# The first expert block of a mixture-of-experts stage takes its rows by a selection product on TensorE instead of a gather

### What is the reference?

```python
def hierarchical_moe(h, w_group, b_group, w_expert, b_expert, w1, w3, w2):
    t = h.reshape(-1, d)                                     # 512 x 1024
    g_prob = jax.nn.softmax(t @ w_group + b_group, axis=-1)  # 4 groups
    g_val, g_idx = lax.top_k(g_prob, 1)
    e_logits = (t @ w_expert + b_expert).reshape(-1, 4, 4)
    in_group = jnp.take_along_axis(e_logits, g_idx[:, :, None], axis=1)[:, 0]
    e_val, e_idx = lax.top_k(in_group, 2)                    # two experts of 16 for each token
    e_w = jax.nn.softmax(e_val, axis=-1) * g_val
    ...
    hid = silu(t @ w1[e]) * (t @ w3[e])                      # for every expert e, 256 wide
    out = sum over e of combine[:, e] * (hid @ w2[e])
```

### Which lines change?

As soon as the slots are known, DVE builds for each tile of 128 tokens a 128 x 128 mask that is `rstd` where a token belongs to a row of the first block, in twelve instructions for each layer. TensorE multiplies the residual `x` by these masks: 32 products for each layer, summed over the four token tiles in banks 0 and 1, which two products with zeros open. The result is what `turn_rows(0)` gave, the normed rows with features on partitions. The gather and the turning of block 0 go, and so do `busy(1)` and `busy(6)`; GpSimd starts with block 1. In layer 1 the load of expert 4 waits for the gather of block 1 instead of that of block 0. The order of DVE's and ScalarE's lists is otherwise as before.

```diff
+        first_rows = [xgT[1][:, c * NT:(c + 1) * NT, :] for c in range(2)]
...
-                    sp.wait_ge(sem("gath1_0"), 16)
+                    sp.wait_ge(sem("gath1_1"), 16)
...
-                for b in range(RUNS):
+                for b in range(1, RUNS):
                     gather(b)
...
-                busy(1)
+                for b in range(2):
+                    pe.matmul(bank[b][:].rearrange("p (a q) -> p a q", q=P), row_base[:, 0, 0, 0:1].broadcast_to([P, P]),
+                              rep(ones[:], 4), start=True, stop=False)
+                for tt in range(NT):
+                    pe.wait_ge(sem(f"d_sel.{l}"), count(f"d_sel.{l}", tt + 1))
+                    for k in range(KD):
+                        last = pe.matmul(bank[k // 4][:, (k % 4) * P:(k % 4 + 1) * P], x[:, tt, k:D:KD], first_rows[0][:, tt, :],
+                                         start=False, stop=(tt == NT - 1 and k % 4 == 3))
+                        if tt == NT - 1 and k % 4 == 3:
+                            last.then_inc(sem(f"pe_t.{l}"), 1)
                 for n in range(2 * NT):
                     pe.wait_ge(sem(f"d_r.{l}"), count(f"d_r.{l}", n + 1))
                     last = mm(bank[6][:, 0:NB], R[:, n, :], Bm[:, n, :], n, 2 * NT)
...
-                    pe.wait_ge(sem(f"gath{l}_{par}"), 16 * (b // 2) + 16)
+                    pe.wait_ge(sem(f"gath{l}_{par}"), 16 * ((b + 1) // 2))
...
-                busy(6)
-                pe.wait_ge(sem(f"d_idx.{l}"), count(f"d_idx.{l}", 1))
-                turn_rows(0)
                 up(0)
                 turn_rows(1)
...
-                act.wait_ge(sem(f"d_idx.{l}"), count(f"d_idx.{l}", 1))
                 turned(0)
...
                 red(slf, picked, ALU.add)
+                for tt in range(NT):
+                    for c in range(2):
+                        dve.tensor_scalar(first_rows[c][:, tt, :], iota[:], slf[:, c, tt:tt + 1], rstd[:, i, tt:tt + 1],
+                                          ALU.is_equal, ALU.mult)
+                    dve.drain()
+                    dve.tensor_tensor(first_rows[0][:, tt, :], first_rows[0][:, tt, :], first_rows[1][:, tt, :], ALU.add
+                                      ).then_inc(sem(f"d_sel.{l}"), 1)
                 ts_(nearest, slf, -0.5 * (P - 1), TO_BLOCK, ALU.add, ALU.add)
```

More of the change, by code:

```diff
@@ L81 @@
     "pe_idx": 1, "d_idx": 1, "over_ids": 1,
+    "d_sel": NT,
     "yg_0": 32, "yg_1": 32, "yg_2": 32, "yg_3": 32,
@@ L98 @@
     "pe_o.1": ("pe_cb", G * NT), "d_yo.1": ("d_xdt", G * NT),
+    "d_sel": ("d_cs", 1),
     "out_stored": ("first_w", 48), "wq0_in": ("x_in", 16), "wkv0_in": ("sums_stored", 16),
@@ L130, in count @@
             elif use:
-                value = value + (int(use) - (base == "x_up")) * PER_USE[base]
+                value = value + (int(use) - (base == "x_up")) * PER_USE[base] + SECOND_LIFE.get(base, (base, 0))[1]
             return value + (base in CREDIT)
```

### Where does the old version spend its time?

One profiled execution on the slowest core, in us unless ns is written; L12 is line 12 of the kernel. 1 busy time (PEld: TensorE's weight loads), 2 busy tenths in 40 slices (PEclk: granted clock), 3 DMA queues, 4 the chain that ended last, 5 costly groups with the idle time before them and its releaser, 6 DMA issues.

```text
span 1299.9 us, 15081 instructions
## 1 busy us (share of the span) xinstructions
PE 1187.5 (91%) x4919; PEld 640.2 (49%) x4919; DVE 645.2 (50%) x1372; ACT 375.4 (29%) x954; POOL 185.1 (14%) x281
## 2 busy tenths in 40 slices
PE   5999999999999999978999979998898897899990
PEld 3566665666666654444444434444554444344440
DVE  2368667676676653364222334168665325322223
ACT  2144444443444330031211203113255532121110
POOL 1012322222222330001000020101200000100002
PEclk9999999999999999997999988999999999999996
DMA  9940983734715526684999967000560025799976
GB/s 330 328 124 28 375 282 92 250 117 149 247 46 223 200 85 238 254 328 191 407 421 419 419 230 241 1 0 1 122 267 1 1 82 211 298 417 420 420 310 222
DMA packets 102714, 285.94 MB, mean 220 GB/s; under 512 B 18224, under 2 KB 51296, under 8 KB 86384
## 3 DMA queue, kind: packets, MB, share of 16 engines
q1 hardware_dynamic: 82816, 245.65, 50.4%
q10 hardware_dynamic: 13776, 22.57, 5.1%
q0 software_dynamic: 6048, 16.79, 3.5%
HBM read 270.24 MB, written 27.85 MB: 229 GB/s over the span
## 4 chain that ended last, share of the span: by engine, by line
PE 61%; issue 12%; DMA 9%; DVE 8%; ACT 3%; DVEq 3%; SPq 2%; POOL 2%; ACTq 0%; POOLq 0%
PE bank L740 49%; DMA wts<-in_moe_w 5%; PE bank L911 2%; DVE work L1743 1%; DMA work<-slot_rows,work 1%; DMA work<-in_ada_w 1%; SPq L455 1%; DVE wts L1743 1%; PE bank L1282 1%; ACT xn L1694 1%; PE bank L1051 1%; POOL work L730 1%; PE bank L1089 1%; DVE xn L2299 1%; PE bank L1295 1%
## 5 line engine op out<-in xcount | busy, mean ns | idle before, releaser
L740 PE MATMUL bank<-wts 128*128 128x512 f32 (+1 forms) x1312 | 457.7, 502 | 0.9 <-DVE work L1743 0.5
L740 PE MATMUL bank<-wts,work 128*128 128x512 f32 (+1 forms) x1088 | 376.2, 595 | 15.2 <-DVEq L2132 6.8
L740 PEld LDWEIGHTS bank<-wts 128*128 128x128 f32 x1312 | 244.9, 190 | 176.8 <-issue 161.7
L740 PEld LDWEIGHTS bank<-wts,work 128*128 128x128 f32 (+1 forms) x1088 | 148.8, 166 | 216.7 <-issue 201.3
L1743 DVE SCALAR_TENSOR_TENSOR work<-work,bank 128x256 f32<-128x256 f32 x58 | 24.3, 419 | 184.2 <-ACT work L1583 163.2
L740 PE MATMUL bank<-work 128*64 128x512 f32 (+2 forms) x336 | 105.0, 578 | 7.3 <-DVE work L2101 4.9
L1365 ACT ACTIVATE work<-bank 128x512 f32<-128x512 f32 (+2 forms) x120 | 62.9, 538 | 154.3 <-PE bank L740 113.9
L1743 DVE SCALAR_TENSOR_TENSOR work<-work 128x512 f32<-128x512 f32 (+4 forms) x121 | 93.8, 776 | 27.3 <-ACT work L1647 19.3
L1743 DVE SCALAR_TENSOR_TENSOR wts<-wts,cond 128x1024 f32<-128x1024 f32 x68 | 87.8, 1292 | 4.1
L1583 ACT ACTIVATE work<-bank 128x256 f32<-128x256 f32 x26 | 10.0, 384 | 227.1 <-PE bank L740 227.1
L698 POOL DMA_INDIRECT work<-xn_rows,work x26 | 26.1, 1005 | 261.5 <-PE bank L1089 217.1
(11 more groups left out here) (233 smaller groups left out, 1288.6 us busy)
## 6 DMA issues: line engine op xcount, KB each, us to landing
wts<-in_moe_w SPq DMA_DIRECT2D x90, 1024.0 KB, 22.7
wts<-in_ada_w SPq DMA_DIRECT2D x10, 4096.0 KB, 13.8
work<-in_moe_w SPq DMA_DIRECT2D x24, 1024.0 KB, 23.9
wts<-in_ssd_w_in SPq DMA_DIRECT2D x15, 1024.0 KB, 11.1
slot_rows<-work ACTq DMA_DIRECT2D x26, 512.0 KB, 7.9
xn<-in_moe_w SPq DMA_DIRECT2D x12, 1024.0 KB, 15.9
wts<-in_ssd_w_in SPq DMA_DIRECT2D x16, 512.0 KB, 12.0
work<-running_sums ACTq DMA_DIRECT2D x32, 256.0 KB, 3.8
```

The costliest lines, as they stand in the source:

```text
L740: return pe.matmul(out, lhsT, rhs, start=(k == 0), stop=(k == n - 1))
```

### What were the times without the change?

| what | value |
|---|---|
| time, median of 3 runs | 1302.64 us (1302.02 to 1303.75) |
| the profiled execution: its own time, its span | 1301.8 us, 1299.9 us |
| mean granted TensorE clock over the span | 0.973 |
| busy: TensorE (PE), DVE, ScalarE (ACT), GpSimd (POOL) | 1187.5, 645.2, 375.4, 185.1 us |
| DMA busy share, 590-595, 595-600, 600-605, 605-610, 610-615 us (layer 0, around the first block) | 0.81, 0.23, 0.31, 0.19, 0.18 |
| DMA busy share, 615-620, 640-660, 680-700, 720-745 us | 1.01, 1.01, 1.01, 1.01 |
| gathers (`DMA_INDIRECT` of `xn_rows`): number, mean on GpSimd | 26, 1005 ns |

### What was expected?

A serial chain bounds the kernel: slots on DVE, row numbers, first block's rows, eviction, up(0). Losing 3 us plus 2.5 us, 5.5 in each of two layers, 11 in all, gives 1313 us, range 1307 to 1320.

### Did it help?

Slower: a run takes 1.8% more time than it did.

The kernel became slower: 1324.54 us median of four runs (1321.24 to 1326.56) against 1302.33 us before. The ratio is 1.0177, with a 95% interval of 1.0161 to 1.0193. The profiled execution took 1325.42 us, its span is 1323.4 us. So 22 us were lost, where 11 had been forecast.

The account below looks back on a forecast made before the run.

Parts of the forecast that it names:

- the price of one selection product: Ahead of the row-number product in each layer: 32 products at 0.22 us each take 7.0 us, more at low clock.
- The chain behind the product: On DVE: first block's eviction stays behind row numbers and their 5.0 us tail; up(0) near 608 against 605.1, 3 us lost.
- The clock: At up(0): without busy(6) TensorE idles about 7 us, so up(0) takes 9.5 us for 7.09, 2.5 us more.
- Loss and end one for one: After up(0): the weight stream is saturated to the stage's end, so a late up(0) end delays the stage equally.
- The sum: Each of two layers: 3 us from up(0) starting late plus 2.5 us from its clock, 5.5; 11 in all.

### Why the change cost twice what was forecast

The change made the kernel 22.2 us slower (1302.33 to 1324.54 us), mainly because the selection product, which stands in front of the row numbers and the first block, reads its stationary operand in steps of 32 bytes and so took twice the time that was put down for it. With the same products on features that lie side by side, the kernel took 1309.05 us, 15.5 us less, which lies inside the forecast's range of 1307 to 1320. So about 15 of the 22 us are the step (14.5 if each version is set against the kernel before as it was run beside it); that version holds the features in another order, but with the right order too, from a copy of x, the 64 instructions of a layer took 7.4 us and the kernel 12.3 us less than with the step (1313.46 to 1301.13 us, both with an early eviction). Below, up(0) and up(1) are the first products of the first and of the second block, and "the slots" the moment when VectorE has the place of every token.

**The step that failed: the price of one selection product.** The forecast put 0.22 us on each of the 32 products of a layer, 7.0 us together, from two products in the trace before whose stationary operands (a triangle and a matrix of ones) lie side by side. `x[:, tt, k:D:KD]` takes every eighth element. Each product took 0.48 us, 15.3 us in layer 0 and 15.5 in layer 1. With nothing but the layout of that operand changed, each of a product's two instructions took 0.24 us as the kernel has it, 0.12 with features side by side or two elements apart, and 0.23 at four elements. The clock is not the reason: it was granted in full from 594 to 606 us, and where it fell to 0.50 in layer 1 the product kept its pace, 14 instructions in 3 us either way. The forecast had the row numbers of layer 0 ready near 601 us; they came at 608.6, 7.6 us later. Layer 0 lost 12.2 us up to the second block and layer 1 11.9, where 5.5 had been forecast for each.

**The chain behind the product: right.** VectorE's eviction of the first block was said to stand behind the row numbers and the 5 us of small work that follow them in its list. The first block's rows were finished at 606.84 us and VectorE evicted them from 613.78. With the eviction put ahead of the row numbers in VectorE's list, and ScalarE's half ahead of its small work, and nothing else changed, the kernel took 1313.46 us, 11 less.

**The clock: right for up(0), not for the end.** Without the fillers TensorE was to idle about 7 us and up(0) to take 9.5 us for 7.1. It idled 6.66 and 6.25 us, the granted clock over 608 to 615 us was 0.61 and over 615 to 619 us 0.50, and up(0) took 9.36 and 9.66 us. Seven fillers in the gap brought it back to 7.09 in both layers, but the time stayed at 1325.39 us. So the 2.5 us that the forecast put down for each layer were not shown to reach the end: layer 0 was 2.5 us shorter, but layer 1's last weights landed 166.3 us after the slots, against 166.6 without fillers. Why they did not come sooner is open.

**Loss and end one for one: right in layer 0, not always in layer 1.** The forecast had a late up(0) delay the stage's end by as much. From the second block's start to the end of layer 0 it was 173.7 us before and 174.1 after. In layer 1 it was 176.5 and 174.1: the store and the gather of the last results took 5.12 and 9.53 us before and 3.62 and 7.83 after, and GpSimd's wait between them 0.9 us more after, which leaves 2.3 us; no cause was tried. And with an early eviction layer 1 took 181.1 us, for a load of 3 MB that waits for a gather then stands in front of the weights for which the first block makes room. Without that wait it was 175.3 us, and the kernel took 1308.32 us.

**The sum.** With features side by side, where the products cost what the forecast had assumed, the second block began 5.0 us later than before in layer 0 and 4.1 in layer 1; 5.5 had been forecast for each. So the parts of the sum other than the product were close up to the second block, and the product's size put the time past the upper end of the range, 1320 us.

**The idea is not at fault.** With x copied side by side by an idle engine, the eviction ahead of the row numbers, the load not waiting and one filler, the kernel took 1294.51 us, 0.9956 of the kernel before (0.9942 to 0.9970). In that version up(1) came 3.7 us sooner after the slots than before the change in layer 0 and 4.1 us in layer 1. The load's wait taken from the kernel before alone gave 1.0003 (0.9993 to 1.0013), so the gain is not that of the wait by itself.

### What carries over to other kernels?

Price a product by rows whose operands have the same layout, not only the same shape: here a stationary operand with one float32 element to 16 bytes took twice as long at the full clock, and an idle engine's copy beforehand took that off the path. Where results are made early, move their consumer up in the list of the engine that evicts them, or they wait there; and where a filler is taken out, look for the idle time that it covered. When the first block starts earlier, look for a wait that was placed for the old order: here it cost nothing that showed while the block was late and about 5 us once it was early.

### What did the runs show of the hardware that was not expected?

The cost of a step in the stationary operand is a jump, not a slope: 192 ns for the median weight load at 4 bytes from element to element, 196 at 8, 330 at 16 and 335 at 32. At 32 bytes the granted clock made no difference: 14 instructions in 3 us at 0.50 and at 1.00, where two instructions with elements side by side took 0.43 and 0.22 us. So at the low clock the step costs little, 0.24 us an instruction against 0.22. The Trainium skill, "TensorE: Matmul & The Clock Gate", section "LDWEIGHTS (loading the stationary operand)", gives a time that depends on the number of columns alone, columns/1.2 ns, by which the estimate here is 107 ns; the spacing of 0.12 us side by side (7.48 us for 64 loads and products, a little of it at the low clock) is near that, the 0.24 us at 32 bytes is not.

ScalarE may show the like. Its copy of a 128 x 1024 tile of x, read in steps of 32 bytes, took 2051 ns, where its square of the same tile, read side by side, took 1052 ns. Whether the step alone makes that difference was not tried.

Where TensorE stood idle for 0.9 us ahead of up(0), behind eight products of 23 columns each (sixteen instructions), up(0) ran partly at 1.2 GHz in three of four cases (8.78 us instead of 7.09; in one of them the granted clock was 0.50 from 606 to 608 us). With a filler in the gap all four took 7.09.
